# A quarter of the first tile's V rows moves from PE to VectorE

**Profile.** How to read it: one execution, slowest core, us unless ns; L and a number is a source line. 1 busy time by engine, 2 the same in 40 slices (tenths; PEclk the granted TensorE clock), 3 DMA queues, 4 the chain that set the end, 5 groups by cost and what they waited for, 6 DMA issues and landing times. The chain is left out here.

```text
span 4870.8 us, 50291 instructions
## 1 busy us (share of the span) xinstructions
PE 4309.4 (88%) x17506; PEld 2767.9 (57%) x17506; DVE 3358.0 (69%) x6895; ACT 961.8 (20%) x2261; POOL 1994.2 (41%) x1842
## 2 busy tenths in 40 slices
PE   8989969869877999999979898898689689999998
PEld 3368847434445665666644786565334556666665
DVE  6947665886878697666630676658688678866666
ACT  2112252212462000000010223422126500000000
POOL 0013340654643565544410233326466255545544
PEclk9989969989998999999999898799899899999999
DMA  8700011896888999999941000039799699999999
GB/s 305 243 18 2 1 54 61 309 378 220 330 300 317 408 408 404 404 408 408 406 163 40 6 1 20 35 136 349 281 330 345 256 369 408 408 405 407 408 406 354
DMA packets 390578, 1279.98 MB, mean 263 GB/s; under 512 B 39724, under 2 KB 79780, under 8 KB 387510
## 3 DMA queue, kind: packets, MB, share of 16 engines
q0 software_dynamic: 221184, 805.40, 43.1%
q1 hardware_dynamic: 169144, 471.36, 25.6%
HBM read 1235.01 MB, written 38.99 MB: 262 GB/s over the span
## 5 line engine op out<-in xcount | busy, mean ns | idle before, releaser
L1881 POOL DMA_INDIRECT z<-in_peer_u,experts x768 | 822.2, 1071 | 794.9 <-DVE state L2306 478.7
L1881 POOL DMA_INDIRECT z<-in_peer_v,experts x768 | 835.0, 1087 | 757.3 <-DVE w L2327 439.2
L2225 PE MATMUL ps<-hT,z 128*128 128x256 f32 x4096 | 925.9, 379 | 0.6 <-ACT o L2004 0.5
L2225 PEld LDWEIGHTS ps<-hT,z 128*128 128x128 f32 x4096 | 778.0, 190 | 214.9 <-issue 120.9
L2306 DVE CUSTOM_DVE_ANT_0 z<-z,o 128x1024 f32<-128x1024 f32 x512 | 624.0, 1223 | 314.3 <-DMA z<-in_peer_u,experts 302.1
L2327 DVE SCALAR_TENSOR_TENSOR w<-z,state,w 128x1024 f32<-128x1024 f32 x508 | 651.5, 1282 | 271.3 <-DMA z<-in_peer_v,experts 260.6
L2235 PE MATMUL ps<-w 128*128 128x512 f32 x1360 | 637.1, 612 | 72.9 <-DVE w L2360 64.0
L2246 PE MATMUL ps<-z,o 128*128 128x512 f32 x1024 | 468.4, 607 | 33.1 <-DMA z<-in_peer_v,experts 21.7
L2235 PEld LDWEIGHTS ps<-w 128*128 128x128 f32 x1360 | 260.4, 195 | 359.2 <-issue 267.8
L2015 ACT ACTIVATE w<-ps 128x256 f32<-128x256 f32 x256 | 98.1, 384 | 1726.4 <-PE ps L2225 1616.0
L2235 PE MATMUL ps<-z,w 128*128 128x512 f32 x688 | 325.8, 618 | 43.5 <-DVE w L2360 41.2
(11 more groups left out here) (455 smaller groups left out, 5896.3 us busy)
## 6 DMA issues: line engine op xcount, KB each, us to landing
z<-in_peer_ut SPq DMA_DIRECT2D x256, 512.0 KB
w<-in_peer_v SPq DMA_DIRECT2D x170, 512.0 KB
z<-in_peer_v SPq DMA_DIRECT2D x86, 512.0 KB
gate<-in_w_mod SPq DMA_DIRECT2D x80, 512.0 KB, 4.6
w<-in_w_in SPq DMA_DIRECT2D x10, 2048.0 KB, 10.4
dense_gates<-z SPq DMA_DIRECT2D x8, 2048.0 KB
dense_gates<-w SPq DMA_DIRECT2D x8, 2048.0 KB
w<-dense_gates SPq DMA_DIRECT2D x16, 1024.0 KB
```

The source lines that it names most:

```text
L1881: eng.indirect_dma_start(slot, None, at_layer_rows(table), bass.IndirectOffsetOnAxis(ap=m.experts[:, i % 2, k:k + 1], axis=0)).then_inc(lo ...
L2225: mm = eng.matmul(to[:, 0:NT], m.table_u[b % TABLE_U][:, c, :], m.hT[:, c, D0:TOK], start=(c == 0), stop=(c == KC - 1))
```

**Old kernel.**

| what | value |
|---|---|
| time, median of 3 runs | 4868.57 us (4866.08 to 4885.96) |
| profiled execution's own time | 4872.9 us |
| its span in the profile | 4870.8 us |
| PE busy | 4309.4 us, 88% of the span |
| VectorE (DVE) busy | 3358.0 us, 69% |
| GpSimd (POOL) busy | 1994.2 us, 41% |
| ScalarE (ACT) busy | 961.8 us, 20% |
| mean DMA rate | 263 GB/s |
| chain that ended last | DMA 15%, PE 9%, DVE 5% named |

**Task.**

```python
def block(x):                                  # x: 128 tokens x 1024
    ...                                        # scores of two key halves, top 16 of each, top 16 of the sums
    best, pos = lax.top_k(cand, PEER_TOPK)
    idx = jnp.take_along_axis(cand_idx, pos, axis=-1)
    g = jax.nn.softmax(best, axis=-1).astype(x.dtype)
    act = jax.nn.gelu(jnp.einsum('nhkd,nd->nhk', U[idx], x))
    return jnp.einsum('nhk,nhkd->nd', g * act, V[idx])
```

**Modification.** Rows k = 3, 7, 11, ... of tile 0's 128 V rows are now multiplied and added by VectorE into `first_sum`, a place in `hT` that is free by then. PE adds the other 96, and ScalarE makes 96 diagonals instead of 128. VectorE's dots of tile 1 and its V rows of tile 0 are taken in the order of the requests. One more VectorE addition joins the two sums ahead of the gate.

```diff
+def first_by_tensor(k):
+    return k % 4 != 3
+FIRST_BY_TENSOR = [k for k in range(SLOTS) if first_by_tensor(k)]
...
 def by_tensor(j):
-    return REQUESTS[j][:2] == (0, 1)
+    return REQUESTS[j][:2] == (0, 1) and first_by_tensor(REQUESTS[j][2])
...
                 for k in range(SLOTS):
-                    eng.wait_ge(diags_ready, k + 1)
-                    row_j = row_here(eng, REQUEST_OF[0, 1, k])
-                    for n in range(2):
-                        mm = eng.matmul(m.ps[:, 4 + n, :], m.diag[:, k % DIAGS, :], row_j[:, n * 512:(n + 1) * 512],
-                                        start=(k == 0), stop=(k == SLOTS - 1))
-                    mm.then_inc(used_t, 1)
+                    if first_by_tensor(k):
+                        d = FIRST_BY_TENSOR.index(k)
+                        eng.wait_ge(diags_ready, d + 1)
+                        row_j = row_here(eng, REQUEST_OF[0, 1, k])
+                        for n in range(2):
+                            mm = eng.matmul(m.ps[:, 4 + n, :], m.diag[:, d % DIAGS, :], row_j[:, n * 512:(n + 1) * 512],
+                                            start=(d == 0), stop=(k == FIRST_BY_TENSOR[-1]))
+                        mm.then_inc(used_t, 1)
...
+                def add_first_row(k):
+                    j = REQUEST_OF[0, 1, k]
+                    row_j = row_here(eng, j).rearrange("p (c n) -> p c n", n=P)
+                    if k == 3:
+                        ins = eng.tensor_scalar(m.first_sum, row_j, m.weight[:, k:k + 1], None, ALU.mult)
+                    else:
+                        eng.wait_ge(used_v, rows_used(j)[0] - 1)
+                        ins = eng.scalar_tensor_tensor(m.first_sum, row_j, m.weight[:, k:k + 1], m.first_sum, ALU.mult, ALU.add)
+                    ins.then_inc(used_v, 1)
+                def mixed_rows(first, last):
+                    for j in range(first, last):
+                        i, phase, k = REQUESTS[j]
+                        if i == 1:
+                            dot(1, k)
+                        elif not first_by_tensor(k):
+                            add_first_row(k)
...
                 PAIRS_STEPS = RANK_STEPS - SHARE_STEPS
+                MIXED, MIXED_END = SLOTS, REQUEST_OF[0, 1, SLOTS - 1] + 1
+                D3_ROWS, D4_ROWS = REQUEST_OF[1, 0, 15] + 1 - MIXED, REQUEST_OF[1, 0, 19] + 1 - MIXED
...
                     rank(1, i, i + 1)
                     if i % 5 == 3 and i // 5 < 16:
-                        dot(1, i // 5)
+                        mixed_rows(MIXED + i // 5 * D3_ROWS // 16, MIXED + (i // 5 + 1) * D3_ROWS // 16)
                 for k in range(4):
-                    dot(1, 16 + k)
+                    mixed_rows(MIXED + D3_ROWS + k * (D4_ROWS - D3_ROWS) // 4, MIXED + D3_ROWS + (k + 1) * (D4_ROWS - D3_ROWS) // 4)
                     rank(3, HEAD_PAIR_STEPS + 5 * k, HEAD_PAIR_STEPS + 5 * (k + 1))
+                done = MIXED + D4_ROWS
                 for b in range(SUBS):
                     rank(2, b * PAIRS_STEPS // SUBS, (b + 1) * PAIRS_STEPS // SUBS)
                     onehots(0, b)
-                    if b < 28:
-                        dot(1, 20 + b)
+                    upto = REQUEST_OF[1, 0, 20 + b] + 1 if b < 28 else MIXED_END if b == SUBS - 1 else REQUEST_OF[0, 1, 64 + 2 * b]
+                    mixed_rows(done, upto)
+                    done = upto
...
                     if k == 68:
-                        eng.wait_ge(used_t, SLOTS)
-                        residual(0, sum_in_banks(4))
+                        eng.wait_ge(used_t, len(FIRST_BY_TENSOR))
+                        first_rows = m.ps[:, 4:6, :].rearrange("p b (c n) -> p (b c) n", n=P)
+                        res_first = eng.tensor_tensor(m.first_sum, m.first_sum, first_rows, ALU.add)
+                        res_first.then_inc(first_summed, 1)
+                        eng.wait_ge(first_summed, 1)
+                        residual(0, m.first_sum.rearrange("p c n -> p c n"))
...
+    m.first_sum = m.hT[:, :, 0:P]
```

More of the change, by code:

```diff
@@ L1734, in stage_experts @@
         gelu_ready, weights_ready = sem("gelu_ready"), sem("weights_ready")
+        first_summed = sem("first_rows_summed")
         tokens_stored, sums = sem("tokens_stored"), sem("residual_steps")
@@ L2027, in _ @@
                         eng.wait_ge(weights_ready, 2)
-                    if k >= DIAGS:
-                        eng.wait_ge(used_t, k - DIAGS + 1)
-                    eng.activation(m.diag[:, k % DIAGS, :], const(m, "ident"), ACT.Copy, scale=m.weight[:, k:k + 1]).then_inc(diags_ready, 1)
+                    if first_by_tensor(k):
+                        n = FIRST_BY_TENSOR.index(k)
+                        if n >= DIAGS:
+                            eng.wait_ge(used_t, n - DIAGS + 1)
+                        eng.activation(m.diag[:, n % DIAGS, :], const(m, "ident"), ACT.Copy, scale=m.weight[:, k:k + 1]).then_inc(diags_ready, 1)
                     if k == FIRST_TURN + 1:
@@ L2328, in add_row @@
                     ins.then_inc(used_v, 1)
+                def add_first_row(k):
[14 more added lines that the diff above has]
+                            add_first_row(k)
                 def residual(t, total):
-                    res(eng.tensor_tensor(m.sum, total, m.gate[:, 1, min(t, 1), :], ALU.mult))
+                    gate, to = m.gate[:, 1, min(t, 1), :], m.sum
+                    if t == 0:
+                        gate, to = gate.rearrange("p (c n) -> p c n", n=P), to.rearrange("p (c n) -> p c n", n=P)
+                    res(eng.tensor_tensor(to, total, gate, ALU.mult))
                     res(eng.tensor_tensor(m.x[:, t, :], m.x[:, t, :], m.sum, ALU.add))
```

**Effect.** Run time went up by 0.53%.

| | before | after |
|---|---|---|
| median of 9 runs | 4880.86 us (4864.53 to 4885.96) | 4906.04 us (4894.31 to 4915.6) |
| ratio | | 1.0053, 95% interval 1.004 to 1.0066 |
| span of the profiled execution | 4870.8 us | 4906.7 us |
| PE busy | 4309.4 us | 4239.7 us |
| VectorE busy | 3358.0 us | 3436.6 us |

The kernel is slower by 0.53%, which is 26 us of 4880 (the two medians lie 25.2 us apart).

The account below looks back on a forecast made before the run. VectorE's fixed-order program was taken to set the start of a dense phase bound by its bytes; 41 us added minus 27 us filled gives about 14 us per layer, 28 us in both: 4896 us, range 4845 to 4940 us.

Parts of the forecast that it names:

- PE gets 58.6 us back per layer: Expert stage: 32 rows of PE work removed per layer, at 1.83 us each, give PE 58.6 us back.
- The additions cost 41.0 us of VectorE per layer: Expert stage: 32 rows at 1.28 us add 41.0 us per layer to VectorE, ahead of ranking and one-hots.
- 27 us of waits for rows can be filled, so 14 us per layer remain, 28 us in all: VectorE, 1160 to 1440 us: 27.0 us of row waits absorb additions; dense phase starts about 14 us later per layer.
- PE's gain pays little, since GpSimd's wait for PE turns into a wait for VectorE: GpSimd's row requests: its 38.7 us wait for PE turns mostly into waiting for VectorE, which frees every fourth slot.
- In the later half DMA at 0.97 leaves little to win: Later half of the stretch before the dense phase: DMA share already 0.97, so little can be won.
- The way to the other side, PE as the pacemaker, 4830 us: Expert stage: the 38.7 us vanish, 19 us saved per layer, about 4830 us; chance of over 0.5% faster 0.18.

**Why the prediction was right.**

The kernel was forecast to lose 28 us and lost 26 (0.53%). The forecast of 4896 us was added to a first median of 4868.6 us; beside the changed kernel's 4906.0 us the kernel before had 4880.9. The larger of the forecast's chances, 0.46, was on a loss of over 0.5%; the measured interval, 0.4 to 0.66%, lies on both sides of that line.

The main cause is VectorE's own time. The change gave it 32 row additions more per layer, in a program order that leads to the dense phase, and that phase has a fixed length by its bytes (969 to 970 us before and after), so each delay before it moves the end. Shown: with 28 of the 32 additions (k from 19 on) the kernel took 4896.1 us (ratio to the kernel before 1.0037), and 4867.9 us (0.9985) when the same 28 instructions, with the same waits, read 8 of the 1024 columns and left the others out of the result. And 32 full additions tied to no row, with PE keeping all its own rows, took 4911.4 us, against 4876.2 us with 8 columns each. The order in which VectorE takes the rows cost nothing: alone it gave 4877.9 us (0.9994).

- *PE gets 58.6 us back per layer.* Too much: its records of these rows fell by 74.3 us in both layers together, 37 per layer, since the rows that stayed cost it 2.05 us each (394.1 us for 192) instead of 1.83, at a granted clock of 0.89 instead of 0.97 in the stretch where VectorE ranks tile 3. The 58.6 us were no term of the sum.
- *The additions cost 41.0 us of VectorE per layer.* Right: its busy time grew by 37.3 us between the first V row and the end of tile 4's ranking.
- *27 us of waits for rows can be filled, so 14 us per layer remain, 28 us in all.* Right in sum: idle time fell by 24.5 us in the first layer, 12.7 us per layer remained, and 26 us were measured. That it came so close is in part luck. Of the 24.5 us only 18.9 were waits for rows (28.3 us before, 9.4 after); the other 5.6 came out of short waits of other kinds, which the forecast held to stay; one for ScalarE fell from 7.9 to 2.9 us. And the forecast took the idle time as one pool, and it wasn't. While VectorE ranks tile 3 it had waited only 4.1 us for rows, and 18.6 us of additions made that stretch 9.3 us longer. While it ranks tile 4 it had waited 24.2 us, and 18.7 us of additions cost 3.5 us. With the 16 late rows alone on VectorE the kernel took 4874.4 us, a ratio of 0.9984 (0.9966 to 1.0001): free. The loss is that of the early half: with the 12 rows from k = 19 to 63 on VectorE as well, 15.4 us of work per layer, it took 4896.1 us, 22 us more.
- *PE's gain pays little, since GpSimd's wait for PE turns into a wait for VectorE.* Right. While VectorE ranks tiles 3 and 4 in the first layer, and without the one wait of 44.8 us that is there in both, GpSimd's wait for PE fell from 47.5 to 25.0 us and its wait for VectorE rose from 7.4 to 32.8 us (most of the 25.4 us that the forecast counted as wait for VectorE before the change, 17.9, came after that ranking). The largest piece wasn't foreseen by name: the slot of the first row given to VectorE is held until VectorE has done its first ranking steps, and all requests stand for 11.6 us. With the work all but removed (8 columns of each row) this tie alone kept the stretch in which VectorE ranks tile 3 at 143 us, and returning the four earliest rows to PE brought it to 132 to 134. With full additions the same return took 5 to 8 us off, 4.6 us of which was the additions' own time: here the tie is mostly hidden behind the work.
- *In the later half DMA at 0.97 leaves little to win.* Not refuted, and not settled. With VectorE nearly free of the additions and 28 rows taken off PE, the later stretch took 153 us, against 158 us with PE keeping all rows. But the stretch before it took 132 to 134 us against 126 to 130, so that over both only 0.5 us per layer were won. The kernels took 4867.9 and 4876.2 us, with overlapping intervals. What PE's relief is worth lies within this scatter.
- *The way to the other side, PE as the pacemaker, 4830 us.* It did not come about. PE lost 74 us of work and its idle time before these rows grew by 73 us.

That PE was busiest before (117 of 132.7 us) spoke for the change. The Trainium skill, in "Perfetto Trace Analysis", section "Identifying the Most-Contended Engine", says that matmul busy time is a poor measure of how near TensorE is to its limit, and that its rate of useful arithmetic (MFU) and the share of its weight loads are to be read instead. By that rule, the trace agrees: weight loads took 50.2 of those 132.7 us (38%), VectorE was busy for 112.6 (85%), and it was VectorE's added work that made the stretch longer.

What stays open: why the stretch in which VectorE ranks tile 4 is 161 to 163 us in the changed kernel and 159 us with only its late rows given away, with the same work in it. Open too is how much of the late rows' being free is owed to PE's relief: with PE keeping all its rows, full additions made that stretch 4.5 to 6.6 us longer than additions of 8 columns.

**What to carry to other kernels.**

Before work is moved to an engine with idle time, the idle time is to be split by stretch and by what it waited for: mainly waits for the thing that comes late anyway can be filled. Here 16 additions were free in one stretch, where PE was relieved of their rows, and the loss came with the 16 in the stretch before it. In a ring of buffers filled in order, a slot given to an engine that is still far from it in its program stops every later request, so hand over only from the point on at which the consumer gets there in time. Here that stop lengthened a stretch by 10 to 11 us when the engine had little else to do, and by 3 us at most behind full work.

**What the runs showed of the hardware.**

PE's granted clock fell from 0.97 to 0.89 in the stretch where it waited for rows (busy 103 of 142 us, before 117 of 133), and its matmuls of V rows took 656 instead of 607 ns in the mean. This isn't what made the kernel slower. With 28 rows on VectorE but 8 columns read of each, the clock was 0.91 and 0.93 in the first layer's two stretches, and the kernel took 4867.9 us. With 32 full additions on VectorE and PE keeping its rows, the clock was 0.97 and 0.94, and it was as slow as the changed kernel. Whether the lower clock costs a few us in a stretch was not separated.

The kernel before ranges over 20 us from run to run. One source shows in the traces: from the 129th request to the first V row on PE it took 48.7 to 59.8 us over the changed kernel and the seven of the experiments, and 59.7 and 50.3 us in the two layers of the kernel before, with the same instructions. In that time and just ahead of it ScalarE stands idle several times for 13 to 26 us before a copy of 0.6 us, and PE's query products wait for it (once 37.0 us); the profile puts the end of these waits down to nothing it shows, to "remote" or to a DMA. What holds ScalarE there was not tried.
